# One moving operand of 512 columns for the high and low activations in three gate-and-up stages

## What was changed

High and low activations lie side by side in one tensor (AHL1, AHL2). A matmul with the high weights takes both as one moving operand of 2 x 256 columns and writes a whole PSUM bank, the high activations' part in columns 0 to 255 and the low activations' part in 256 to 511. The matmul with the low weights adds to columns 0 to 255. Gate and up thus take a bank each, a pair of banks per chunk, in a ring of three pairs (banks 0 to 5). ScalarE copies columns 256 to 511 of both banks to SBUF, VectorE adds columns 0 to 255 to them there, and the work goes on from SBUF. In a stage's first chunk the gate and up tiles now alternate for each k tile. Since banks 0 to 5 are taken, transposes of parameters and context and the norm's sums move to banks 6 and 7, and the context is transposed in two parts. In the diff the moved parameter transposes (bank 1 to bank 7) are left out, and VectorE's side of the two-part context.

```diff
@@ -161,7 +161,7 @@
     TOTAL += _n
 CHUNKS = dict(STAGES)
 
-STAT_BANK = [0, 4, 0, 0, 0, 4, 3, 3, 6, 6, 0, 6, 6]
+STAT_BANK = [6, 4, 0, 0, 6, 4, 3, 3, 6, 6, 0, 6, 6]
 MODC = 24
 MODS = 2 * MODC
 
@@ -234,8 +234,10 @@
         WHI = at("WHI", [P, RING, CH], 40 * K, F32R)
         WLO = at("WLO", [P, RING, CH], 64 * K, F32R)
 
-        AHI1, ALO1 = at("AHI1", [P, KT, TX], 88 * K, F32R), at("ALO1", [P, KT, TX], 104 * K, F32R)
-        AHI2, ALO2 = at("AHI2", [P, KT, TB], 88 * K, F32R), at("ALO2", [P, KT, TB], 104 * K, F32R)
+        AHL1 = at("AHL1", [P, 2, 2 * KT, TX], 88 * K, F32R)
+        AHI1, ALO1 = AHL1[:, 0, 0:KT, :], AHL1[:, 1, 0:KT, :]
+        AHL2 = at("AHL2", [P, 2, KT, TB], 88 * K, F32R)
+        AHI2, ALO2 = AHL2[:, 0, :, :], AHL2[:, 1, :, :]
         BIAS = [at("BIAS0", [P, 8, TX], 96 * K), at("BIAS1", [P, 8, TX], 112 * K)]
 
         SHI1, SLO1 = at("SHI1", [P, RING, 2, TX], 120 * K, F32R), at("SLO1", [P, RING, 2, TX], 132 * K, F32R)
@@ -333,6 +335,11 @@
         def ring1(j):
             return PS[:, 4 + j % 3, :].rearrange("p (t n) -> p t n", t=2)
 
+        def ringw(j):
+
+            s = 2 * ((j + 2) % 3)
+            return PS[:, s:s + 2, :]
+
         def projected(b):
 
             return PS[:, (5, 6, 7, 4)[b], :].rearrange("p (t n) -> p t n", t=2)
@@ -634,6 +641,10 @@
                     split_w(i, c + AHEAD)
                     if i is None and j == 0:
                         norm_std(pre, 2)
+                    act.wait_ge(S("pe_done"), lin(i, 3, c + 1))
+                    if inst or j >= RING:
+                        act.wait_ge(S("h"), lin(i, 3, FT * inst + j - RING + 1))
+                    act.activation(GU[:, j % RING, :, :], ringw(j)[:, :, TX:TB], ACT.Copy).then_inc(S("gu_lo"), 1)
                     act.wait_ge(S("gu"), lin(i, 3, FT * inst + j + 1))
                     act.activation(GU[:, j % RING, 0, :], GU[:, j % RING, 0, :], ACT.Silu).then_inc(S("sil"), 1)
                     if inst == 0 and i is None and j == 0:
@@ -915,7 +926,13 @@
                     act.wait_ge(S("pe_done"), lin(i, 3, c + 1))
                     if j >= RING:
                         act.wait_ge(S("h"), lin(i, 3, FT * inst + j - RING + 1))
-                    act.activation(SIL[:, j % RING, 0:nt], ring2(j, nt)[:, 0, :], ACT.Silu).then_inc(S("sil"), 1)
+                    if layer == 0:
+                        act.activation(SIL[:, j % RING, 0:nt], ring2(j, nt)[:, 0, :], ACT.Silu).then_inc(S("sil"), 1)
+                    else:
+                        act.activation(SIL[:, j % RING, :].rearrange("p (t n) -> p t n", t=2), ringw(j)[:, :, TX:TB], ACT.Copy)\
+                           .then_inc(S("gu_lo"), 1)
+                        act.wait_ge(S("gu_sum"), lin(i, 3, 2 * FT + j + 1))
+                        act.activation(SIL[:, j % RING, 0:TX], SIL[:, j % RING, 0:TX], ACT.Silu).then_inc(S("sil"), 1)
                 steps(act, f"gu{layer}", silus2, tail=1)
                 down(f"dn{layer}", inst, HB2, SHI2, nt)
 
@@ -1040,17 +1057,19 @@
                         norm_row(pre, 2)
                     else:
                         split_w(i, c + AHEAD)
-                    dve.wait_ge(S("pe_done"), lin(i, 3, c + 1))
-                    dve.tensor_tensor(GU[:, j % RING, :, :], ring1(j), over_tiles(RT[:, 0:TX], 2), ALU.mult)\
+                    dve.wait_ge(S("gu_lo"), lin(i, 3, FT * inst + j + 1))
+                    dve.tensor_tensor(GU[:, j % RING, :, :], ringw(j)[:, :, 0:TX], GU[:, j % RING, :, :], ALU.add).then_inc(S("gu_sum"), 1)
+                    dve.wait_ge(S("gu_sum"), lin(i, 3, FT * inst + j + 1))
+                    dve.tensor_tensor(GU[:, j % RING, :, :], GU[:, j % RING, :, :], over_tiles(RT[:, 0:TX], 2), ALU.mult)\
                        .then_inc(S("gu"), 1)
                     dve.wait_ge(S("sil"), lin(i, 3, FT * inst + j + 1))
                     dve.tensor_tensor(HB1[:, bass.ds(lin(i, 3, j), 1), :], GU[:, j % RING, 0:1, :], GU[:, j % RING, 1:2, :],
                                       ALU.mult).then_inc(S("h"), 1)
-                    if inst == 0 and i is None and j < 2:
+                    if inst == 0 and i is None and j < 3:
                         if j == 0:
                             later_parameters()
                         else:
-                            context()
+                            context(j - 1)
                 steps(dve, f + "_gu", hidden1, tail=1)
                 down(f + "_dn", inst, HB1, SHI1, SLO1, TX)
 
@@ -1463,9 +1482,14 @@
                     if i is None and j == FT - 1:
                         first_hidden(inst, HB2, SHI2, SLO2, nt)
                     split_w(i, c + AHEAD)
+                    if layer == 1:
+                        dve.wait_ge(S("gu_lo"), lin(i, 3, 2 * FT + j + 1))
+                        both = SIL[:, j % RING, :].rearrange("p (t n) -> p t n", t=2)
+                        dve.tensor_tensor(both, ringw(j)[:, :, 0:TX], both, ALU.add).then_inc(S("gu_sum"), 1)
                     dve.wait_ge(S("sil"), lin(i, 3, FT * inst + j + 1))
-                    dve.tensor_tensor(HB2[:, bass.ds(lin(i, 3, j), 1), 0:nt], SIL[:, j % RING:j % RING + 1, 0:nt],
-                                      ring2(j, nt)[:, 1:2, :], ALU.mult).then_inc(S("h"), 1)
+                    other = ring2(j, nt)[:, 1:2, :] if layer == 0 else SIL[:, j % RING:j % RING + 1, TX:TB]
+                    dve.tensor_tensor(HB2[:, bass.ds(lin(i, 3, j), 1), 0:nt], SIL[:, j % RING:j % RING + 1, 0:nt], other, ALU.mult)\
+                       .then_inc(S("h"), 1)
                 steps(dve, f"gu{layer}", hidden2, tail=1)
                 down(f"dn{layer}", inst, HB2, SHI2, SLO2, nt)
                 dve.wait_ge(S("pe_done"), FIRST[f"dn{layer}"] + FT // 2)
@@ -1507,6 +1531,18 @@
                         if ready and t == 0:
                             ready(k)
                         last = product(out, *weights(c, t, k, width), hi[:, k, 0:n], lo[:, k, 0:n], k == 0, k == k_tiles - 1)
+                last.then_inc(S("pe_done"), 1)
+
+            def by_pairs(i, c, out, both, ready=None):
+
+
+                chunk_ready(i, c)
+                for a, b in [(k, t) for k in range(KT) for t in range(2)] if ready else [(k, t) for t in range(2) for k in range(KT)]:
+                    if ready and b == 0:
+                        ready(a)
+                    whi, wlo = weights(c, b, a, 2 * P)
+                    pe.matmul(out[:, b, :], whi, both[:, :, a, 0:TX], start=a == 0, stop=False, skip_group_check=True)
+                    last = pe.matmul(out[:, b, 0:TX], wlo, both[:, 0, a, 0:TX], start=False, stop=a == KT - 1, skip_group_check=True)
                 last.then_inc(S("pe_done"), 1)
 
             def by_halves(c, outs, hi, lo, x_lo, ctx_lo):
@@ -1601,17 +1637,18 @@
                 pe.wait_ge(S("in_bias"), 48)
                 pe.matmul(PS[0:16, 3, 0:384], REL[:, :], ONEHOT[:, :], start=True, stop=True).then_inc(S("mm_ext"), 1)
 
-            def context():
-
-                pe.wait_ge(S("in_ctx"), 16)
-                pe.wait_ge(S("n_std"), 1)
-                pe.wait_ge(S("par_ev"), 4)
-                pe.wait_ge(S("p_ev"), 1)
-                pe.wait_ge(S("ext_ev"), 1)
-                for b in range(4):
+            def context(part):
+
+                if part == 0:
+                    pe.wait_ge(S("in_ctx"), 16)
+                    pe.wait_ge(S("n_std"), 1)
+                    pe.wait_ge(S("par_ev"), 4)
+                else:
+                    pe.wait_ge(S("c_ev"), 2)
+                for b in range(2 * part, 2 * part + 2):
                     for k in (2 * b, 2 * b + 1):
                         for t in range(2):
-                            last = pe.transpose(PS[:, b, k % 2 * TX + t * P:k % 2 * TX + t * P + P], CS[:, t, k * P:k * P + P],
+                            last = pe.transpose(PS[:, 6 + b % 2, k % 2 * TX + t * P:k % 2 * TX + t * P + P], CS[:, t, k * P:k * P + P],
                                                 IDENT[:, :])
                     last.then_inc(S("tr_c"), 1)
 
@@ -1625,28 +1662,28 @@
                         pe.wait_ge(S("par_ev"), 2)
                         pe.wait_ge(S("x_ev"), 4)
                     if j >= RING:
-                        pe.wait_ge(S("gu"), lin(i, 3, FT * inst + j - RING + 1))
-                    out = ring1(j)
-                    by_columns(i, c, [out[:, 0, :], out[:, 1, :]], AHI1, ALO1, TX,
-                               ready=wait_k("act_lo", 3 * KT * inst) if first else None)
+                        pe.wait_ge(S("gu_sum"), lin(i, 3, FT * inst + j - RING + 1))
+                    if inst == 0 and j == 2:
+                        pe.wait_ge(S("p_ev"), 1)
+                        pe.wait_ge(S("ext_ev"), 1)
+                    by_pairs(i, c, ringw(j), AHL1, ready=wait_k("act_lo", 3 * KT * inst) if first else None)
                     if j == inst and i is None:
                         norm_sum_added(2 * inst, pre)
-                    if inst == 0 and j < 2:
```

(23 more changed lines are left out.)

## The computation

```python
D_MODEL, SEQ, D_FF = 1024, 256, 2816

def swiglu(x, w_gu, w_down):
    g, u = jnp.split(x @ w_gu, 2, axis=-1)
    return (jax.nn.silu(g) * u) @ w_down

# first block
f = swiglu(rms_norm(h, ffn1_pre_g[i]), ffn1_w_gu[i], ffn1_w_down[i])
...
f = swiglu(rms_norm(h, ffn2_pre_g[i]), ffn2_w_gu[i], ffn2_w_down[i])
# second block, per layer
x = x + gate2 * swiglu_2(modulate(rms_norm_2(x, norm_ffn[layer]), shift2, scale2), w_gate_up[layer], w_down[layer])
```

## The kernel as it stood

| what | before |
|---|---|
| time, median of three runs | 2069.59 us (2067.56 to 2072.17) |
| profiled execution: its own time, its span | 2069.35 us, 2067.6 us |
| TensorE matmul busy | 1943.8 us (94%) |
| TensorE weight load busy | 1679.8 us (81%) |
| VectorE busy | 989.4 us (48%) |
| ScalarE busy | 758.5 us (37%) |
| share of TensorE in the chain that ended last | 86% |
| DMA, mean over the span | 137 GB/s |

### One profiled run, no edit

The page is one execution under the profiler, slowest core; times in us unless marked ns, Lnnn a source line. Parts: engine busy times, 40 slices in busy tenths (PEclk is TensorE's granted clock), DMA queues, the critical chain, the costliest instruction groups (busy, mean ns, idle before and its releaser), DMA issues.

```text
span 2067.6 us, 28397 instructions
## 1 busy us (share of the span) xinstructions
PE 1943.8 (94%) x11844; PEld 1679.8 (81%) x11844; DVE 989.4 (48%) x1126; ACT 758.5 (37%) x918; POOL 111.7 (5%) x106
## 2 busy tenths in 40 slices
PE   7999998899987999889999899999989989989998
PEld 6989896798986878767887788887867777989997
DVE  5545475554556426663324422223344565554453
ACT  5334435333445324154222412222234435343342
POOL 3000201200022000000000100000010000000000
PEclk9999999999998999999999899999989989999998
DMA  8996386498433312002232233322233211546651
GB/s 253 318 311 231 122 287 261 126 330 259 179 123 126 102 61 93 4 1 64 100 102 82 61 102 96 87 101 102 91 112 116 86 37 62 183 123 184 183 183 41
DMA packets 288753, 283.44 MB, mean 137 GB/s; under 512 B 8760, under 2 KB 265669, under 8 KB 282515
## 3 DMA queue, kind: packets, MB, share of 16 engines
q1 hardware_dynamic: 287312, 279.56, 42.6%
q0 software_dynamic: 1120, 2.46, 0.4%
q10 hardware_dynamic: 227, 0.06, 0.0%
HBM read 280.84 MB, written 1.07 MB: 136 GB/s over the span
## 4 chain that ended last, share of the span: by engine, by line
PE 86%; DVE 7%; ACT 4%; POOL 2%; issue 1%; DMA 0%; SPq 0%; DVEq 0%; ACTq 0%
PE PS L1490 25%; PE PS L1491 24%; PE PS L1492 24%; PE PS L1564 2%; PE PS L1556 2%; PE PS L1958 1%; PE PS L1812 1%; PE PS L1908 1%; PE PS L1946 1%; PE PS L1921 1%; POOL X L537 1%; DVE WLO L936 1%; ACT PB L850 1%; POOL SQ L521 1%; DVE RT L974 1%
## 5 line engine op out<-in xcount | busy, mean ns | idle before, releaser
L1490 PE MATMUL PS<-AHI,WHI 128*128 128x256 f32 (+1 forms) x2480 | 809.5, 326 | 49.2 <-DVE ALO L1202 23.0
L1491 PE MATMUL PS<-ALO,WHI 128*128 128x256 f32 (+1 forms) x2480 | 793.4, 320 | 0.0
L1492 PE MATMUL PS<-AHI,WLO 128*128 128x256 f32 (+1 forms) x2480 | 792.7, 320 | 0.0
L936 DVE TENSOR_TENSOR WLO<-RAW,WHI 128x2048 fp32r<-128x2048 f32 x210 | 485.2, 2311 | 445.9 <-ACT WHI L582 445.9
L1490 PEld LDWEIGHTS PS<-AHI,WHI 128*128 128x128 f32 x2480 | 484.6, 195 | 121.1 <-issue 51.1
L1491 PEld LDWEIGHTS PS<-ALO,WHI 128*128 128x128 f32 x2480 | 486.8, 196 | 30.3 <-issue 1.4
L1492 PEld LDWEIGHTS PS<-AHI,WLO 128*128 128x128 f32 x2480 | 486.1, 196 | 29.3
L582 ACT ACTIVATE WHI<-RAW 128x2048 fp32r<-128x2048 f32 x210 | 400.4, 1908 | 289.3 <-PE PS L1492 271.4
L1490 PE MATMUL PS<-SHI,WHI 128*128 128x256 f32 (+1 forms) x704 | 218.2, 310 | 2.3 <-DVE HB L1467 2.3
L1491 PE MATMUL PS<-SLO,WHI 128*128 128x256 f32 (+1 forms) x704 | 217.9, 310 | 0.0
L1492 PE MATMUL PS<-SHI,WLO 128*128 128x256 f32 (+1 forms) x704 | 217.9, 309 | 0.0
(11 more groups left out here) (248 smaller groups left out, 1712.7 us busy)
## 6 DMA issues: line engine op xcount, KB each, us to landing
RAW<-in_w_in_dram SPq DMA_DIRECT2D x98, 512.0 KB, 4.4
MRAW<-in_w_mod_dram SPq DMA_DIRECT2D x48, 1024.0 KB, 6.7
RAW<-in_ffn_w_gu_dram SPq DMA_DIRECT2D x88, 512.0 KB, 7.5
RAW<-in_w_gate_up_dram SPq DMA_DIRECT2D x88, 512.0 KB, 4.9
RAW<-in_ffn_w_down_dram SPq DMA_DIRECT2D x44, 512.0 KB, 4.2
RAW<-in_w_down_dram SPq DMA_DIRECT2D x44, 512.0 KB, 3.9
RAW<-in_w_out_dram SPq DMA_DIRECT2D x24, 512.0 KB, 4.4
RAW<-in_w_o_attn_dram SPq DMA_DIRECT2D x16, 512.0 KB, 3.9
```

The lines of the kernel that those rows point to most:

```text
L936: dve.tensor_tensor(WLO[:, c % RING, :], RAW[:, c % RING, :], WHI[:, c % RING, :].bitcast(F32), ALU.subtract)\
L1490: pe.matmul(out, whi, xhi, start=first, stop=False, skip_group_check=shared)
L1491: pe.matmul(out, whi, xlo, start=False, stop=False, skip_group_check=shared)
L1492: return pe.matmul(out, wlo, xhi, start=False, stop=last, skip_group_check=shared)
```

## Forecast, written ahead of the run

TensorE was taken as the limit in the 256-token gate-and-up stages; 14.1 us from merged matmuls plus 1 us from alternating gate and up, with no new wait, gave 2055 us, range 2049 to 2063 us.

## On the chip

New time over old: 0.9967, so close to no change.

| | before | after |
|---|---|---|
| time, median | 2069.2 us (2066.84 to 2072.17, 6 runs) | 2062.13 us (2060.97 to 2063.91, 6 runs) |
| ratio to before, 95% interval | | 0.9967 [0.9954, 0.998] |
| profiled execution: its own time, its span | 2069.35 us, 2067.6 us | 2060.97 us, 2058.9 us |
| TensorE matmul busy | 1943.8 us | 1931.0 us |
| VectorE busy, ScalarE busy | 989.4, 758.5 us | 1034.2, 796.9 us |

The kernel is about 7 us faster by the medians, half of what was forecast; the profiled execution after is the fastest of its six, so the two spans differ by 8.7 us. Of these, 7.8 us lie in the three changed stages and what follows is about them; the other 0.9 us lie outside.

What follows compares the result with a forecast made beforehand.

Steps and rivals of the forecast that it cites:

- The price of a matmul's fixed part: Gate-and-up stages: each matmul carries about 0.0133 us beside its columns, so three matmuls' 0.360 us becomes 0.3467 us for two.
- I expect no new wait for TensorE: Gate-and-up stages: the added copy and add, about 0.6 and 0.69 us per chunk, would not make TensorE wait.
- the steady ring: Three bank pairs in gate-and-up give two chunks, some 11 us, before TensorE needs the banks again.
- both about half busy: Gate-and-up stages: VectorE and ScalarE at about half load; VectorE would go to about 0.6 with the change.
- the 1.3 that were forecast: The chain from a finished chunk to its hidden values would grow by about 1.3 us through copy and add.
- All 14.1 us on the path: Three stages of 22 chunks, 16 triples each: 1056 x 0.0133 us = 14.1 us saved, all shortening the kernel.
- the full 0.213 us per chunk: Predicted saving in each chunk of the three changed stages, from 16 triples losing 0.0133 us each.
- 1 us for alternating gate and up: First chunk: interleaving the two output tiles fills gaps where TensorE waits for activations, estimated at 1 us.
- DMA as the next limit, up to 3 us kept back: Chunks with modulation loads: transfers, at DMA share 1.02 and 303 GB/s, must deliver 3% more; could withhold up to 3 us.

## Looking back

### Why the prediction was wrong in size

The forecast was 2055 us, some 15 us less: 14.1 us from 1056 matmuls that lose their fixed part, all of it on the path, 1 us from alternating gate and up, and no new wait. The kernel went from 2069.2 to 2062.13 us, 7 us less. The main cause is that the copy, the add and the bank pairs, which were to cost nothing, make TensorE wait where stages begin and end, and that the wide matmul gives 9.7 us by the ratios (10.8 in the traces) and not 14.1. With that structure in place but three matmuls of 256 columns again, the kernel took 2072.0 us beside 2070.04 for the kernel before, 2.9 us more by the ratio. That kernel still alternates gate and up in the first chunks, which is worth 1.9 us in the traces; so the structure itself costs nearer 5 us, an estimate from the two. In the traces of the three stages 10.75 us of the wide matmul and 1.9 of the alternation, less 4.84 for the structure, make the 7.81 us measured there.

- **The price of a matmul's fixed part: right.** 256 columns every 0.120 us and 512 every 0.2267 us gave 0.3467 us for the pair; 12 pairs after the change take 4.16 us, 0.3467 each. Chunks without modulation fell from 5.76 to 5.55 us. The Trainium skill, "TensorE: Matmul & The Clock Gate", section "Back-to-back issue gap", states a start-to-start distance of N/2.4 ns and about 2.5 ns more for an isolated warm matmul, and that in a stream of weight loads and matmuls the distance is set by both; by its 2.5 ns 1056 merged matmuls would give 2.6 us as an estimate. The trace, with a weight load before each matmul, shows 13.3 ns, and the measurement decides.
- **"I expect no new wait for TensorE": the step that failed.** The reasoning looked at the steady ring, where it holds: in steady chunks TensorE waits for nothing. (That VectorE and ScalarE were both about half busy was read loosely, 48 and 56% for the one and 33 and 39% for the other; it changed nothing.) It did not look at the seams, where no further chunk covers the longer chain. At the end of the third stage the down projection waits for the last hidden tile. Copy and add now stand in front of it besides Silu and product, and the add waits 0.8 us for a weight split before it on VectorE, which works in program order. The chain grew by 2.15 us and not by the 1.3 that were forecast: from the last matmul of the stage to the first of the next it is 3.36 us in place of 1.21, and TensorE is idle for 3.08 us of it in place of 0.93. The granted clock of the next chunk is then 0.77 in place of 1.00, and it takes 7.3 us in place of 5.9. With that wait moved to the last-but-one chunk's sum alone, the kernel took 2058.06 us, 5.0 us less by the ratios. Of the 4.8 us that the traces show for it, 3.4 are what the change had added at this seam, the largest single part of the missed gain; the rest is mainly a gap that the kernel before had too.
- **All 14.1 us on the path: too much.** Two stretches did not give the full 0.213 us per chunk. In 26 chunks with modulation matmuls the gain was 0.145 us, 1.8 us short in all; with three narrow matmuls the period is the old 6.94 us, so this comes with the wide one. In every second of these chunks the pairs of matmuls are 0.354 us apart and not 0.346, from end to end; why is open. And where a chain through ScalarE and VectorE sets the start of a chunk, a faster chunk before it brings nothing: the last chunk of the third stage takes 8.79 us with the wide matmul and with three narrow ones, and from chunk 2 to chunk 3 of the second stage it is 8.82 us with either. There the kernel before needed 8.10 us, and its next chunk 5.82 where the changed kernel needs 7.21: a new add stands in the chain from the norm's sum to the weight split, a second wait that the prediction left out, 2.1 us.
- **1 us for alternating gate and up: about right.** Without the alternation the kernel took 2066.9 us, but half of its runs had a lower granted clock, 0.959 to 0.963 on the mean, and in the one of them that was profiled 5.3 us of the loss lie in stages that the change does not touch; the other half had a median of 2063.5 us, 1.3 us over the changed kernel, and the traces make the alternation worth 1.9 us. In the first chunk of the second stage it gave 2.9 us, of which the next chunk gave back 1.0. In the first stage the split of the context transposes, which was taken for free, added a wait of 1.8 us.
- **DMA as the next limit, up to 3 us kept back: it kept back nothing that the trace shows.** TensorE is busy 48.00 of 48 us at 315 GB/s, 4% above the 303 of before.
- **The range** of 2049 to 2063 us held the time, at its upper edge; the size of the gain was missed by half.

### What to carry to other kernels

Price a change of the inner loop in the steady state from the distances of starts, and then walk separately over each seam: the first chunks, the last chunk, and the first chunk of the next stage. Here the work moved onto engines at half load cost nothing in the middle of a stage and more than its own latency at the seams, and an idle TensorE paid twice where its clock fell. When a buffer layout changes, look again at each wait that the old layout needed: here one of them could be relaxed, and that was worth 5.0 us by the ratios, about what the new structure had cost.

### What the runs showed of the hardware that was not expected

A longer gap at the same place also cost clock. Behind a gap with TensorE idle for 0.93 us the first down chunk ran at a granted clock of 1.00; behind one of 3.08 us its matmuls came 0.21 us apart for a part of the chunk, the clock's mean over it was 0.77, and it took 1.5 us more. With three narrow matmuls in the same structure it was alike (idle 2.9 us, 7.22 us for the chunk). In the second stage the chunk behind a wait of 2.0 us ran at 1.00 and took 5.82 us; behind one of 2.8 us it ran at 0.77 and took 7.21. No run changed the length of a gap in steps, so where between the two it begins to cost is not shown.

In chunks with modulation matmuls the wide matmul gave only 0.145 us per chunk in place of 0.213. The first pair behind a group of them is not the reason: its two starts are 0.337 us apart in place of 0.227 with the wide matmul (126.275 to 126.612 us), but 0.222 in place of 0.120 with the narrow one, so 0.10 to 0.11 us is lost there in either kernel. The loss is in the pace: chunks of 6.84 and 6.75 us alternate over the whole stretch, with pairs 0.354 and 0.346 us apart, while those with narrow matmuls are all 6.94 us.
